# Raw rows into the first projections, a split first search and a new slot order in the opening of a two-layer decoder trunk

## The chip, the cores and the metric

One core of one Trainium2 chip runs the whole kernel in one launch. The metric is device time in microseconds (us), from the first to the last instruction of the core with what lies around them; lower is better. The engines named below are TensorE (PE), VectorE (DVE), ScalarE (ACT), GpSimd (POOL) and SyncE (SP). SP issues the loads of dense weights, GpSimd issues the gathers of expert rows.

## The reference, cut to what matters

One sequence of 256 tokens with 1024 features, everything in float32. Layer 0 is a gated short convolution and an expert layer (PEER); layer 1 is an attention and another expert layer.

```python
def rmsnorm(x, g):
    y = xf * lax.rsqrt(jnp.mean(xf * xf, axis=-1, keepdims=True) + RMS_EPS)
    return y * g

def short_conv_mixer(xn, w_in, conv_k, w_out):
    b_gate, c_gate, h = jnp.split(xn @ w_in, 3, axis=-1)
    u = c_gate * h
    conv = sum over 3 taps of shifted u * conv_k[i]
    return (b_gate * conv) @ w_out

def one_chunk(xc):                       # 128 tokens of the expert layer
    q = (xc @ w_query).reshape(C, 8, 2, 128)
    s = einsum('chpd,hpnd->chpn', q, subkeys)
    s1, i1 = top_k(s[:, :, 0], 16); s2, i2 = top_k(s[:, :, 1], 16)
    cand = s1[..., :, None] + s2[..., None, :]
    top_s, top_c = top_k(cand, 16)
    idx = i1[top_c // 16] * 128 + i2[top_c % 16]
    act = gelu(einsum('chkd,cd->chk', u_tbl[idx], xc))
    coef = softmax(top_s) * act
    return einsum('chk,chkd->cd', coef, v_tbl[idx])
```

Of each token and head 16 rows of 4 KB are fetched from the table u and 16 from the table v. That makes 2 layers x 2 chunks x 8 heads x 32 = 1024 gathers of 128 rows, 0.524 MB each.

## The kernel before, in words

The 256 tokens are two chunks of 128, one token per partition. A **step** is one head of one chunk: 16 u rows, dot products with the normed token on VectorE (`dot_group`, L1526), gelu and gate on ACT, coefficients (L1545), seven of eight v rows summed on TensorE with diagonal matrices (`combine`, L815), the eighth added by VectorE (`add_row`, L1517). A step has two groups of eight rows. There are eight buffers for u rows and eight for v rows; GpSimd (`gather_pair`, L632 to L664) issues, group by group, eight u gathers and then eight v gathers. Each u gather waits for the dot that used its buffer (`dot_done`), each v gather for the row sum that used it (`v_used`, `v_added`). VectorE's `find_experts` (L1473 to L1502) turns the scores of the next step into 16 row numbers.

The opening has to compute chunk 0's convolution mixer before the first scores. `conv_w_in` is read in twelve blocks of 1 MB (four groups j of 256 columns, three parts each: h, c gate, b gate, that is part 2, 1, 0). `to_features` (L709) multiplies one block, 16 matmuls recorded as 32 instructions. Then come four blocks of `conv_w_out` (`out_half`, L778), the add into the stream h (`add_mixer`, L1450), the norm, the transposition, the query of head 0 and its scores. Chunk 1's convolution reads the same twelve blocks once more, in the order `LATER` = groups 1, 2, 3, 0; the first three groups stand ahead of the first weighted sum, the last one behind it.

Weights have no memory of their own in the opening. `w_place` is a list of places: 0 to 2 are the ring, 3 to 10 are pairs of u and v row buffers (3 is u0 and u1, 10 is v6 and v7), 11 to 14 are kept blocks, 15 and 16 are scores of chunks 1 and 0, 17 is `soft_diag`, 18 is `gain_ffnT`. `EARLY_SLOTS` (L369) gives the place of each block in the order in which SP loads them; SP (L579 to L595) waits, before it loads a block into a used place, until the last product that reads the earlier block is done (`wait_freed`), and all later loads stand behind that wait. GpSimd waits in the same way for weights held in its row buffers (`early_weights_used`, L625). The blocks are: convolution 0 to 5, subkeys, convolution 6 to 11, output 0 to 3, queries of heads 0 to 7.

TensorE, ACT and VectorE each run a hand-written order: `fills` (L65 and following) is the sequence of PSUM banks that TensorE fills and who empties them, and an order on one engine that waits holds up everything behind it on that engine. On TensorE the order after chunk 0's output is: convolution (chunk 1, group 1, part 2), transposed subkeys, transposed norm, query 0, scores 0, the other eight parts of chunk 1's groups 1, 2 and 3, query 1, scores 1, and then the weighted sums of step 0.

Of the kernel before, what the change touches and what calls it, by code (L numbers as in the profile page):

```python
# [29 lines left out]
P = 128  # L30
# [10 lines left out]
GROUP = 8  # L41


def trunk(nc, x, norm_mix, norm_ffn, conv_w_in, conv_kernel, conv_w_out, norm_kv, w_kv,
# [48 lines left out]
    fill("act", "side", "vectors")  # L93
    for j in range(NB):
        if j < CH:
            for half in range(2):
                fill("dve", "side", "turn", "mix0", j, half)
        fills_of_conv(0, j)
    EARLY = LATER[0]
    fill("act", 0, "conv", 1, EARLY, 2)  # L100
    for q in range(2 * HEADS // 4):
        fill("act", (2, 3, 0, 2)[q], "subkeys", 0, q)
    for half in range(2):
        fill("act", (3, 0)[half], "turn", "ffn0", 0, half)
    fill("act", 2, "query", 0, 0, 0)
    fill("act", 3, "score", 0, 0, 0)
    fill("dve", 1, "conv", 1, EARLY, 1)
    fill("dve", 0, "conv", 1, EARLY, 0)
    for j, at in ((LATER[1], (2, 3, 2)), (LATER[2], (1, 0, 1))):
        for (part, by), bank in zip(PARTS, at):  # L110
            fill(by, bank, "conv", 1, j, part)
    fill("act", 2, "query", 0, 0, 1)
    fill("act", 3, "score", 0, 0, 1)
# [5 lines left out]
    QUERY_SLOT = {asked: i % 2 for i, asked in enumerate([(0, 0), (0, 1), AT_ONCE] + [ASKED[t] for t in sorted(ASKED)] + LAST_ASKED)}  # L119
# [249 lines left out]
    EARLY_SLOTS = [1, 2, 18, 17, 0, 3, 16, 4, 5, 6, 7, 8, 9, 11, 12, 13, 14, 15, 0, 1, 2, 11, 12, 13, 14]  # L369
# [12 lines left out]
    with ExitStack() as ctx:  # L382
# [60 lines left out]

        def work(c, part):
# [51 lines left out]
        consts = sem("consts")  # L496
        w_landed = [sem(f"w_landed{j}") for j in range(len(w_place))]
# [34 lines left out]
        def query_slot(layer, c, hd):  # L532
            return QUERY_SLOT[c, hd]
# [8 lines left out]
        def wait_input(eng, norm, c):  # L542
# [3 lines left out]
            elif norm == "ffn0" and c == 0:  # L546
                eng.wait_ge(out_added, 2)
# [23 lines left out]
        def _(sp):  # L571
            sp.dma_start(h[:, 0, :], x[0, 0:P, :]).then_inc(x_loaded[0], 16)
            sp.dma_start(vec_rows[0:2 * KT, :], norm_mix.rearrange("l (k p) -> (l k) p", p=P)).then_inc(vec_loaded, 16)
            sp.dma_start(vec_rows[2 * KT:3 * KT, :], norm_kv.rearrange("(k p) -> k p", p=P)).then_inc(vec_loaded, 16)
            sp.dma_start(vec_rows[6 * KT:7 * KT, :], norm_ffn[1].rearrange("(k p) -> k p", p=P)).then_inc(vec_loaded, 16)
            sp.dma_start(vec_rows[7 * KT:8 * KT, :], norm_final.rearrange("(k p) -> k p", p=P)).then_inc(vec_loaded, 16)
            sp.dma_start(vec_rows[8 * KT:9 * KT, :], norm_ffn[0].rearrange("(k p) -> k p", p=P)).then_inc(vec_loaded, 16)
            sp.dma_start(vec_rows[3 * KT:6 * KT, :], conv_kernel[0].rearrange("t (k p) -> (t k) p", p=P)).then_inc(vec_loaded, 16)
            for m, (w, rows, col) in enumerate(blocks):  # L579
                if m == 2:  # L580
# [25 lines left out]
        def _(pool):  # L606
# [26 lines left out]
            def gather_pair(i):  # L633

                for b in range(2):
                    n = 2 * i + b
                    pool.wait_ge(expert_ready, n + 1)
                    pool.sem_inc(slot_clear, 1)
                    for g in range(GROUPS):
                        for j in range(GROUP):  # L640
                            if not (isinstance(n, int) and n == 0 and g == 0):
# [9 lines left out]
                        for j in range(GROUP):  # L651
                            k = g * GROUP + j
                            if isinstance(n, int) and n == 0 and g == 0:
# [19 lines left out]
        def _(pe):  # L673
# [35 lines left out]
            def to_features(bank, w, xt, tokens):  # L709

                for s in range(2):
                    for k in range(KT):
                        last = nc.tensor.matmul(bank[:, s * tokens:(s + 1) * tokens], w[:, k, s * P:(s + 1) * P], xt[:, k, :],  # L713
# [3 lines left out]
            def to_tokens(bank, w, xt):  # L717

                for k in range(KT):
                    last = nc.tensor.matmul(bank, xt[:, k, :], w[:, k, :], start=(k == 0), stop=(k == KT - 1))  # L720
                return last
# [55 lines left out]
            def out_half(c, half):  # L777

                bank = take("out0", half) if c else sums[:, half, :]
                for q in range(2):  # L780
                    last = to_tokens(bank[:, q * COLS:(q + 1) * COLS], weights_of("out0", 2 * half + q),
                                     gatedT[:, :, c * P:(c + 1) * P])
                last.then_inc(bank_done if c else out_done, 1)

            def transpose_norm(norm, c):
                pe.wait_ge(normed, normed_count(norm, c))
                for half in range(2):
                    bank = take("turn", norm, c, half)
                    for q in range(4):
                        k = 4 * half + q  # L790
                        last = nc.tensor.transpose(bank[:, q * P:(q + 1) * P], normed_at(norm, c)[:, k * P:(k + 1) * P], ident[:])
                    last.then_inc(bank_done, 1)
# [4 lines left out]
            def score(layer, c, hd):  # L797
# [3 lines left out]
                for p in range(2):  # L801
                    last = nc.tensor.matmul(bank[:, p * P:(p + 1) * P], queryT[:, query_slot(layer, c, hd), p, :],  # L802
# [205 lines left out]

            pe.wait_ge(consts, 10)
# [3 lines left out]
            for half in range(2):  # L1013
                spread_half(xn_near[:, half, :], 8, half).then_inc(gain_spread, 1)


            def conv_group(c, j, parts=PARTS):
                for part, _ in parts:
                    to_features(take("conv", c, j, part), weights_of("conv", j, part), xT[:, :, c * P:(c + 1) * P], P)

            for j in range(NB):
                if j < CH:
                    transpose_norm("mix0", j)
                if j == 0:
                    wait_read(pe, "turn", "mix0", 0, 1)
                conv_group(0, j)
            wait_read(pe, "conv", 0, NB - 1, 0)
# [67 lines left out]
        def _(act):  # L1095
# [21 lines left out]
            def norm_sums(norm, c):  # L1117
# [3 lines left out]
                act.wait_ge(means, normed_count(norm, c))  # L1121
                own(nc.scalar.activation(stat[:, 2, c:c + 1], stat[:, 1, c:c + 1], ACT.Ln))
                nc.scalar.activation(stat[:, 3, c:c + 1], stat[:, 2, c:c + 1], ACT.Exp, scale=-0.5).then_inc(estimates, 1)
# [4 lines left out]

            def turned_norm(norm, c, dst):
                for half in range(2):  # L1130
                    read(("turn", norm, c, half), dst[:, 4 * half:4 * half + 4, :], by_tokens)
# [3 lines left out]
            def queries(layer, c, hd):  # L1135

                slot = query_slot(layer, c, hd)
                if last_in_slot[slot]:
# [643 lines left out]
```

## Time and profile before

| | us |
|---|---|
| median of 3 runs (1568.9 to 1569.21) | 1569.0 |
| the profiled execution | 1570.21 |
| its span, first to last instruction | 1568.5 |
| TensorE busy | 1281.0 (82%) |
| VectorE busy | 1054.7 (67%) |
| GpSimd busy | 991.2 (63%) |
| ScalarE busy | 360.6 (23%) |
| moved by DMA | 607.08 MB, mean 387 GB/s |

The page gives the span in 40 equal slices of 39.2 us and the share of each engine in it. The timeline gives instructions in order of time, several of one kind merged into one line; the stages give busy time, granted TensorE clock and DMA rate of a stretch. The chain of waits is the chain of work that ended last, followed back from the end. The chain is shared by the gathers of u rows (40% of the span), VectorE's dots (12%) and TensorE.

### The profile page before, as it was taken

To read this page: it belongs to the slowest core of one execution; us is meant where nothing else is said; L and a number is where in the kernel's file an instruction comes from. 1 tells how busy PE (TensorE), PEld (TensorE's weight loads), DVE (VectorE), ACT (ScalarE), POOL (GpSimd) and SP (SyncE) were. 2 spreads that over 40 slices of the span, in tenths; PEclk is the share of its full clock that TensorE was granted. 3 is DMA by queue.
4 is the path that set the end of the run, shared out by engine and by line. 5 is a ranking of instruction groups with operands and counts; after the bars stand their busy time and mean duration, and the time that the engine had idled before them with its cause. 6 is when DMAs were issued, how large, how long until landed. Compare 5 with 4: busy or idle time off the path is not lost.

```text
span 1568.5 us, 17306 instructions
## 1 busy us (share of the span) xinstructions
PE 1281.0 (82%) x4887; PEld 744.2 (47%) x4887; DVE 1054.7 (67%) x2478; ACT 360.6 (23%) x840; POOL 991.2 (63%) x1038
## 2 busy tenths in 40 slices
PE   8999788887778987848877798889988896666676
PEld 8996544444335554323444355645444462222232
DVE  2267677676678657758576866577687777777775
ACT  1102222221122222222221231333222222111111
POOL 0037657766776755656666674557667767777773
PEclk9999999998889998978999899999998997888888
DMA  9659999999999999999999999999999999999996
GB/s 317 194 200 389 397 400 409 404 407 407 408 409 405 373 400 406 409 397 408 403 403 404 408 401 399 405 380 409 382 405 410 409 403 409 409 408 410 410 409 267
DMA packets 197530, 607.08 MB, mean 387 GB/s; under 512 B 17548, under 2 KB 50388, under 8 KB 197460
## 3 DMA queue, kind: packets, MB, share of 16 engines
q0 software_dynamic: 147456, 536.94, 86.6%
q1 hardware_dynamic: 50004, 69.25, 12.5%
q8 instruction: 39, 0.64, 0.2%
q14 instruction: 31, 0.25, 0.0%
HBM read 605.07 MB, written 1.05 MB: 386 GB/s over the span
## 4 chain that ended last, share of the span: by engine, by line
DMA 41%; DVE 20%; PE 16%; issue 14%; POOL 5%; ACT 2%; POOLq 1%; SPq 0%; DVEq 0%; ACTq 0%
DMA rows<-in_peer_u,expert 40%; DVE rows L1526 12%; PE sums L815 6%; PE banks L713 5%; DVE h L1517 4%; POOL rows L648 4%; POOL rows L663 2%; PE banks L728 1%; PE sums L720 1%; DMA rows<-in_peer_v,expert 1%; PE sums L827 1%; PE banks L720 1%; DVE find L1466 0%; ACT xn L1120 0%; ACT soft_diag L1166 0%
## 5 line engine op out<-in xcount | busy, mean ns | idle before, releaser
L815 PE MATMUL sums<-rows,soft_diag 128*128 128x512 f32 x1764 | 855.1, 645 | 248.5 <-ACT soft_diag L1166 246.8
L1526 DVE SCALAR_TENSOR_TENSOR rows<-rows,xn_near 128x1024 f32<-128x1024 f32 x512 | 608.1, 1218 | 301.9 <-DMA rows<-in_peer_u,expert 296.1
L815 PEld LDWEIGHTS sums<-rows,soft_diag 128*128 128x128 f32 x1764 | 360.2, 208 | 711.9 <-issue 499.0
L663 POOL DMA_INDIRECT rows<-in_peer_v,expert x512 | 502.4, 981 | 307.4 <-issue 112.5
L648 POOL DMA_INDIRECT rows<-in_peer_u,expert x512 | 486.7, 951 | 249.7 <-issue 215.4
L1158 ACT ACTIVATE gelu<-dots 128x8 f32<-128x8 f32 (+1 forms) x65 | 13.5, 208 | 698.4 <-DVE rows L1526 698.3
L1166 ACT ACTIVATE soft_diag<-ident,coef 128x128 f32<-128x128 f32 x446 | 137.4, 388 | 28.9 <-DVE coef L1545 28.9
L1517 DVE SCALAR_TENSOR_TENSOR h<-rows,coef,h 128x1024 f32<-128x1024 f32 x63 | 80.7, 1281 | 0.0
L713 PE MATMUL banks<-xT,wring 128*128 128x128 f32 x608 | 74.7, 285 | 6.1 <-DMA wring<-in_attn_w_q 4.3
L713 PEld LDWEIGHTS banks<-xT,wring 128*128 128x128 f32 x608 | 73.6, 201 | 10.5 <-issue 7.5
L1112 ACT ACTIVATE scores<-banks 128x256 f32<-128x256 f32 (+1 forms) x46 | 20.8, 456 | 205.4 <-PE banks L802 103.0
L1158 ACT ACT_TABLE_LOAD x41 | 52.6, 1283 | 0.7
L713 PE MATMUL banks<-xT,rows 128*128 128x128 f32 x448 | 50.4, 275 | 0.0
L713 PEld LDWEIGHTS banks<-xT,rows 128*128 128x128 f32 x448 | 50.2, 192 | 0.0
L1595 DVE SCALAR_TENSOR_TENSOR soft_diag<-banks,soft_diag 128x512 f32<-128x512 f32 (+1 forms) x8 | 7.7, 958 | 60.0 <-ACT soft_diag L1191 60.0
L1526 DVE DVE_READ_ACCUMULATOR rows<-rows,xn_near 128x1 f32 x512 | 42.1, 82 | 0.0
L1150 ACT ACT_TABLE_LOAD x31 | 39.8, 1283 | 0.5
L728 PE MATMUL banks<-gain_ffnT,wring 128*128 128x128 f32 x256 | 29.8, 276 | 1.5 <-ACT gain_ffnT L1112 1.5
L728 PEld LDWEIGHTS banks<-gain_ffnT,wring 128*128 128x128 f32 x256 | 29.3, 192 | 3.4 <-ACT gain_ffnT L1112 2.0
L713 PEld LDWEIGHTS banks<-xT,wkept 128*128 128x128 f32 x256 | 29.4, 192 | 1.4 <-issue 1.4
L728 PEld LDWEIGHTS banks<-xT,wring 128*128 128x128 f32 x256 | 29.4, 192 | 1.3 <-issue 1.0
L728 PE MATMUL banks<-xT,wring 128*128 128x128 f32 x256 | 29.7, 276 | 0.0
(159 smaller groups left out, 950.0 us busy)
## 6 DMA issues: line engine op xcount, KB each, us to landing
wring<-in_w_kv SPq DMA_DIRECT2D x14, 1024.0 KB, 16.5
wring<-in_peer_w_query SPq DMA_DIRECT2D x8, 1024.0 KB, 13.5
rows<-in_peer_u,expert POOLq DMA_INDIRECT x512, 12.0
rows<-in_peer_v,expert POOLq DMA_INDIRECT x512, 12.0
wkept<-in_peer_w_query SPq DMA_DIRECT2D x8, 1024.0 KB, 16.8
rows<-in_conv_w_in SPq DMA_DIRECT2D x7, 1024.0 KB, 11.8
wring<-in_attn_w_q SPq DMA_DIRECT2D x7, 1024.0 KB, 17.1
wkept<-in_conv_w_out SPq DMA_DIRECT2D x4, 1024.0 KB, 11.9
```

Of the source, the lines that this page charges most:

```text
L648: pool.indirect_dma_start(u_row[j], None, u_table, bass.IndirectOffsetOnAxis(ap=expert[b][:, k:k + 1], axis=0)).then_inc(u_landed[j], 16)
L663: pool.indirect_dma_start(v_row[j], None, v_table, bass.IndirectOffsetOnAxis(ap=expert[b][:, k:k + 1], axis=0)).then_inc(v_landed[j], 16)
L713: last = nc.tensor.matmul(bank[:, s * tokens:(s + 1) * tokens], w[:, k, s * P:(s + 1) * P], xt[:, k, :], start=(k == 0), stop=(k == KT - 1))
L720: last = nc.tensor.matmul(bank, xt[:, k, :], w[:, k, :], start=(k == 0), stop=(k == KT - 1))
L728: last = nc.tensor.matmul(bank[:, s * P:(s + 1) * P], w[:, k, s * P:(s + 1) * P], xt[:, kh * KT // 2 + k, :], start=(kh == 0 and k == 0 an ...
L815: last = nc.tensor.matmul(sums[:, half, :], diag[:, k % GROUP, :], v_row[k % V_SLOTS][:, half * 512:(half + 1) * 512], start=(first and k ...
L1112: nc.scalar.activation(dst, view(banks[:, fills[n][1], :]), ACT.Copy, scale=scale).then_inc(bank_read["act"], 1)
L1150: nc.scalar.activation(gate[b][:], top[b][:], ACT.Exp, bias=negmax[:, b:b + 1], accum_out=gate_sum[:, b:b + 1]).then_inc(gate_done, 1)
L1158: nc.scalar.activation(gelu[b][:, ks], dots[b][:, ks], ACT.Gelu).then_inc(gelu_done, 1)
L1166: nc.scalar.activation(diag[:, j, :], ident[:], ACT.Copy, scale=coef[b][:, k:k + 1]).then_inc(diag_ready, 1)
L1517: nc.vector.scalar_tensor_tensor(out=h[:, chunk, :], in0=v_row[BY_PE], scalar=coef[b][:, g * GROUP + BY_PE:(g + 1) * GROUP], in1=h[:, chun ...
L1526: nc.vector.scalar_tensor_tensor(out=u_row[j], in0=u_row[j], scalar=1.0, in1=xn_near[:, :, :].rearrange("p a d -> p (a d)"), op0=ALU.mult, ...
```

## The change

What it does, in the order of the opening:

- SP no longer loads the small norm vectors; ACT's queue does. The second chunk of x is loaded behind four blocks of weights and not two.
- TensorE runs two matmuls on the constant -1 as soon as it is set. Chunk 0's raw rows are transposed and multiplied; the norm's factor of each token is put in behind: `factor` (a matmul of -1 with a diagonal of the factors, negated) multiplies the convolution's result, `factor_sq` the part h (which VectorE now reads). Chunk 1 is transposed ahead of group 2 and not of group 1.
- The first output product starts before the last group's gating is done and waits for it at its last two steps.
- After the output: the stream's halves are scaled by the norm's gain and transposed one after the other; `first_query` multiplies them half by half, and the norm factor is put into the scores (`scored` with a scale). Only one quarter of the subkeys is turned ahead of the first query, the third and fourth only around query 1. The convolution part that stood ahead of the first query stands behind it.
- `first_experts` hands out the first eight row numbers before it looks for the other eight; GpSimd waits for each eight apart. The first v gathers go in the order 6, 7, 0 to 5.
- The subkeys are loaded behind `conv_w_out`, and `EARLY_SLOTS` is another list.
- VectorE runs four and four dots of the first group around chunk 1's group 1, and the coefficients before group 2.

```diff
-    EARLY_SLOTS = [1, 2, 18, 17, 0, 3, 16, 4, 5, 6, 7, 8, 9, 11, 12, 13, 14, 15, 0, 1, 2, 11, 12, 13, 14]
+    EARLY_SLOTS = [1, 2, 18, 3, 4, 5, 6, 7, 8, 9, 17, 0, 11, 12, 13, 14, 16, 15, 0, 1, 2, 11, 12, 13, 14]
...
         for part, _ in PARTS:
             stream_whole(conv_w_in[0], part * D + j * COLS, ("conv", 1, j, part), "conv", j, part)
-        if j == 1:
-            stream_whole(peer_subkeys[0], None, ("subkeys", 0, 3), "subkeys", 0)
     for q in range(NB):
         stream_whole(conv_w_out[0], q * COLS, ("out0", q // 2), "out0", q)
+    stream_whole(peer_subkeys[0], None, ("subkeys", 0, 3), "subkeys", 0)
...
-                    pool.wait_ge(expert_ready, n + 1)
+                    opening = isinstance(n, int) and n == 0
+                    pool.wait_ge(expert_ready, 1 if opening else n + 2)
                     pool.sem_inc(slot_clear, 1)
                     for g in range(GROUPS):
+                        if opening and g:
+                            pool.wait_ge(expert_ready, 2)
...
-                        for j in range(GROUP):
+                        for j in (6, 7, 0, 1, 2, 3, 4, 5) if opening and g == 0 else range(GROUP):
...
+            pe.wait_ge(consts, 5)
+            for n in (4, 2):
+                nc.tensor.matmul(sums[:, 0, 0:n * P], minus1[:], minus1[:].unsqueeze(1).to_broadcast([P, n, P]), start=True, stop=True)
...
+            pe.wait_ge(x_loaded[0], 16)
             for half in range(2):
-                spread_half(xn_near[:, half, :], 8, half).then_inc(gain_spread, 1)
...
+                transpose_half("mix0", 0, half, h[:, 0, :])
+            spread_half(xn_near[:, 0, :], 8, 0).then_inc(gain_spread, 1)
+            wait_read(pe, "turn", "mix0", 0, 0)
+            conv_group(0, 0, RAW_PARTS[:1], ("turn", "mix0", 0, 1))
+
+            pe.wait_ge(normed, normed_count("mix0", 0))
+            nc.tensor.matmul(take("factor")[:, 0:P], minus1[:], factor_diag, start=True, stop=True).then_inc(bank_done, 1)
+            conv_group(0, 0, RAW_PARTS[1:])
+            spread_half(xn_near[:, 1, :], 8, 1).then_inc(gain_spread, 1)
...
-            conv_group(1, LATER[0], PARTS[:1])
-            transpose_subkeys(0)
-            transpose_norm("ffn0", 0)
-            wait_read(pe, "turn", "ffn0", 0, 1)
-            query(0, 0, 0)
+            pe.wait_ge(scaled, 1)
+            transpose_half("ffn0", 0, 0, xn)
+            transpose_subkeys(0, [0])
+            pe.wait_ge(scaled, 2)
+            transpose_half("ffn0", 0, 1, xn)
+            first_query()
+            transpose_subkeys(0, [1])
             score(0, 0, 0)

-            conv_group(1, LATER[0], PARTS[1:])
-            for j in LATER[1:3]:
+            wait_read(pe, "turn", "mix0", 1, 1)
+            for j in LATER[:3]:
                 conv_group(1, j)
+            transpose_subkeys(0, [2])
             query(0, 0, 1)
+            transpose_subkeys(0, [3])
             score(0, 0, 1)
...
+            wait_filled(act, "conv", 1, LATER[2], 1)
+            weigh(0, 0, 0)
+            turned_subkeys(0, [2])
             queries(0, 0, 1)
-            weigh(0, 0, 0)
+            turned_subkeys(0, [3])
             scored(0, 0, 1)
...
+                if c == 0:
+                    wait_read(dve, "factor")
+                    wait_filled(dve, "conv", c, j, 2)
+                    nc.vector.tensor_tensor(conv_h[:, j % 2, :, at], bank_of("conv", c, j, 2)[:, 0:2 * n].rearrange("p (s t) -> p s t", s=2),
+                                            factor_sq.unsqueeze(1).to_broadcast([P, 2, P]), ALU.mult).then_inc(bank_read["dve"], 1)
...
+                if c == 0:
+                    need(mark(nc.vector.tensor_tensor(y, y, factor.unsqueeze(1).to_broadcast([P, 2, P]), ALU.mult)))
...
             wait_read(dve, "score", 0, 0, 0)
-            find_experts(0, 0, 0, 0)
-
-
+            first_experts()
+
+
+            near(0)
+            dot_group(0, 0, 0, range(4))
             conv_group(1, LATER[0])
-            near(0)
-            dot_group(0, 0, 0, range(3))
+            dot_group(0, 0, 0, range(4, GROUP))
+            coefficients(0, 0, 0)
             conv_group(1, LATER[1])
-            dot_group(0, 0, 0, range(3, GROUP))
-            coefficients(0, 0, 0)
             conv_group(1, LATER[2])
             wait_read(dve, "score", 0, 0, 1)
             find_experts(1, 1, 1, 0)
```

## Rows read from the trace of the kernel before

**Rows 1.** The page's strip of bytes moved, 40 slices of the span:

```profile
GB/s 317 194 200 389 397 400 409 404 407 407 408 409 405 373 400 406 409 397 408 403 403 404 408 401 399 405 380 409 382 405 410 409 403 409 409 408 410 410 409 267
```

**Rows 2.** Stages of 10 us: length, busy time (instructions) by engine, clock, DMA share, GB/s:

```profile
90.00:100.00 10.00, 10.00 (x92) 10.00 (x91) 7.46 (x23) 0.67 (x3) 3.94 (x4) 1.00 0.56 180
100.00:110.00 10.00, 10.00 (x92) 10.00 (x92) 7.50 (x18) 0.38 (x1) 5.76 (x7) 1.00 1.00 354
110.00:120.00 10.00, 7.82 (x67) 7.44 (x66) 5.42 (x12) 2.58 (x6) 6.55 (x7) 1.00 0.86 304
120.00:130.00 10.00, 10.00 (x24) 4.41 (x24) 9.49 (x39) 1.71 (x6) 7.50 (x8) 1.00 1.00 387
130.00:140.00 10.00, 10.00 (x78) 8.89 (x77) 9.93 (x19) 3.35 (x5) 7.57 (x8) 1.00 1.03 408
140.00:150.00 10.00, 10.00 (x43) 5.93 (x42) 4.82 (x15) 2.37 (x8) 7.50 (x8) 1.00 1.04 394
```

**Rows 3.** Timeline, TensorE's opening: start, duration, operation, number of instructions, idle before:

```profile
5.03 0.31 PE L1012 MATMUL banks<-ident,vec_rows 48*128 48x48 f32 x1 [5.03 <-DMA vec_rows<-in_conv_kernel]
5.27 3.78 PE L855 MATMUL xn_near<-vec_rows,ident 72*128 72x128 f32 x16
8.84 1.91 PE L791 MATMUL banks<-ident,value 128*128 128x128 f32 x8
11.54 9.72 PE L713 MATMUL banks<-xT,wring 128*128 128x128 f32 x64 [0.78 <-DVE xT L1446]
```

**Rows 4.** Chain of waits, convolution and output products: start, duration, what:

```profile
58.45 14.08 PE sums L720 x64
...
84.69 32.17 PE banks L713 x288
```

**Rows 5.** Timeline, from the output product to the first row numbers:

```profile
72.57 0.69 DVE L1456 TENSOR_TENSOR h<-sums,h 128x512 f32<-128x512 f32 x1 [6.21 <-PE sums L720]
...
83.98 0.71 PE L802 MATMUL banks<-subT,soft_diag 128*128 128x128 f32 x4 [0.47 <-ACT soft_diag L1112]
...
84.73 0.38 ACT L1112 ACTIVATE scores<-banks 128x256 f32<-128x256 f32 x1 [0.80 <-PE banks L802]
...
88.94 0.43 DVE L1464 MAX8 top<-find 128x8 f32<-128x256 f32 x1
...
93.91 0.17 DVE L1502 TENSOR_SCALAR expert<-expert_f 128x16 uint32<-128x16 f32 x1
```

**Rows 6.** Timeline, gathers 1, 17, 33 and one behind a wait; the first dot:

```profile
95.15 1.22 POOL L648 DMA_INDIRECT rows<-in_peer_u,expert  x1 [92.18 <-issue]
...
99.97 1.22 DVE L1526 SCALAR_TENSOR_TENSOR rows<-rows,xn_near 128x1024 f32<-128x1024 f32 x1 [2.20 <-DMA rows<-in_peer_u,expert]
...
119.06 0.93 POOL L648 DMA_INDIRECT rows<-in_peer_u,expert  x1 [0.30 <-issue]
...
139.01 0.94 POOL L648 DMA_INDIRECT rows<-in_peer_u,expert  x1 [0.30 <-DVE rows L1526]
...
203.32 0.94 POOL L663 DMA_INDIRECT rows<-in_peer_v,expert  x1 [8.85 <-PE sums L815]
```

**Rows 7.** Query loads: the first's issue, its landing (85 to 95), two (135 to 150):

```profile
88.30 0.37 SPq L594 DMA_DIRECT2D wring<-in_peer_w_query  x1
...
wring<-in_peer_w_query SPq DMA_DIRECT2D x1, 1024.0 KB, 5.3
...
wring<-in_peer_w_query SPq DMA_DIRECT2D x2, 1024.0 KB, 22.3
```

**Rows 8.** Stages as in group 2, granted clock in the opening and around 195:

```profile
10.00:20.00 10.00, 9.22 (x59) 8.82 (x58) 2.92 (x8) 1.94 (x5) 0.00 (x0) 1.00 1.09 356
...
190.00:200.00 10.00, 10.00 (x43) 8.48 (x43) 0.69 (x1) 1.54 (x6) 3.56 (x4) 0.81 1.03 404
```

**Rows 9.** Timeline, TensorE: weighted sums, output product of chunk 1 after a pause:

```profile
119.74 12.28 PE L815 MATMUL sums<-rows,soft_diag 128*128 128x512 f32 x28 [1.70 <-ACT soft_diag L1166]
...
189.56 9.29 PE L720 MATMUL banks<-wkept,value 128*128 128x256 f32 x32 [6.56 <-DVE h L1459]
```

More of the change, by code:

```diff
@@ L442, in trunk @@
         kvT, mixT = xT[:, :, 0:P], xT[:, :, P:T]
+        first_queryT = [xn[:, 2 * P * i:2 * P * (i + 1)].rearrange("p (s t) -> p s t", t=P) for i in range(2)]
+        factor_diag, factor, factor_sq = (find[:, P * i:P * (i + 1)] for i in range(3))
         def work(c, part):
@@ L781, in out_half, with transpose_half @@
                     last = to_tokens(bank[:, q * COLS:(q + 1) * COLS], weights_of("out0", 2 * half + q),
-                                     gatedT[:, :, c * P:(c + 1) * P])
+                                     gatedT[:, :, c * P:(c + 1) * P], last_group=(c == 0 and half + q == 0))
                 last.then_inc(bank_done if c else out_done, 1)
+            def transpose_half(norm, c, half, src):
+                bank = take("turn", norm, c, half)
+                for q in range(4):
+                    k = 4 * half + q
+                    last = nc.tensor.transpose(bank[:, q * P:(q + 1) * P], src[:, k * P:(k + 1) * P], ident[:])
+                last.then_inc(bank_done, 1)
             def transpose_norm(norm, c):
@@ L787, in transpose_norm, with first_query @@
                 for half in range(2):
[L788 to L792, printed above, removed]
+                    transpose_half(norm, c, half, normed_at(norm, c))
+            def first_query():
+                bank, w = take("query", 0, 0, 0), weights_of("query", 0, 0)
+                for kh in range(2):
+                    wait_read(pe, "turn", "ffn0", 0, kh)
+                    for s in range(2):
+                        for k in range(kh * KT // 2, (kh + 1) * KT // 2):
+                            last = nc.tensor.matmul(bank[:, s * P:(s + 1) * P], w[:, k, s * P:(s + 1) * P], xT[:, k, 0:P],
+                                                    start=(s == 0 and k == 0), stop=(k == KT - 1), skip_group_check=True)
+                last.then_inc(bank_done, 1)
             def query(layer, c, hd):
@@ L1120, in norm_sums, with turned_subkeys, turned_half, turned_norm @@
                 nc.scalar.activation(normed_at(norm, c), h[:, c, :], ACT.Square, accum_out=stat[:, 0, c:c + 1]).then_inc(squares, 1)
+                estimate(norm, c)
+            def turned_subkeys(layer, quarters=range(2 * HEADS // 4)):
+                for j in quarters:
+                    read(("subkeys", layer, j), subT[:, 4 * j:4 * j + 4, :], by_tokens)
+            def turned_half(norm, c, half, dst):
+                read(("turn", norm, c, half), dst[:, 4 * half:4 * half + 4, :], by_tokens)
+            def turned_norm(norm, c, dst):
+                for half in range(2):
+                    turned_half(norm, c, half, dst)
+            def estimate(norm, c):
                 act.wait_ge(means, normed_count(norm, c))
@@ L1316, in conv_group, with half_squares @@
                      lambda bank: bank[:, 0:2 * P].rearrange("p (s t) -> p s t", s=2))
[L1318 to L1326 removed]
+            def half_squares(half):
+                act.wait_ge(out_added, half + 1)
+                if half:
+                    act.wait_ge(half_squared, 1)
+                nc.scalar.activation(find[:, :], h[:, 0, half * 512:(half + 1) * 512], ACT.Square,
+                                     accum_out=stat[:, 5 * half, 0:1]).then_inc(squares if half else half_squared, 1)
+            half_squares(0)
+            turned_half("ffn0", 0, 0, xT[:, :, 0:P])
+            turned_subkeys(0, [0])
+            half_squares(1)
+            turned_half("ffn0", 0, 1, xT[:, :, 0:P])
+            estimate("ffn0", 0)
             queries(0, 0, 0)
+            turned_subkeys(0, [1])
             scored(0, 0, 0)
[L1329 removed]
+            for j in LATER[:2]:
+                conv_group(1, j)
             gates(0, 0)
```

208 lines of the change are left out of this document (129 added, 79 removed).

## Prediction

> **What bounds the kernel now.** The first view to read is the strip of bytes moved [rows 1]: from the fourth of its 40 slices on it stands near 400 GB/s to the end, whatever the engines do. Only the second and third slices (39 to 118 us) stand near 200. So from about 95 us the kernel is bound by the DMA engines that fetch the expert rows (1024 gathers of 0.524 MB each, 537 MB), and the rest is bound by how early and how unbroken that stream runs. A change in the opening is worth what it moves the **bytes delivered**, not what it moves one engine. The second view is the stages [rows 2]: from 90 to 140 us 1.80 + 3.54 + 3.04 + 3.87 + 4.08 = 16.3 MB arrive, and afterwards 3.94 MB in each 10 us. The third is the opening as instructions [rows 3 to 6]: TensorE is the chain until the first scores, VectorE's search follows, and GpSimd then issues gathers.
>
> I call E the end of the 64 output matmuls of chunk 0. Before, E is 58.45 + 14.08 = 72.5 [rows 4], the first scores are in SBUF at 85.1 [rows 5], the first gather goes out at 95.15, the 17th (group 1 of step 0) at 119.06 and the 33rd (step 1) at 139.01 [rows 6].
>
> **Opening of TensorE.** Raw rows are transposed, so the chain squares, estimate, scaling goes off the path. TensorE still needs the vectors: transposed at 5.03 as now (their loads go out on ACT's queue at about the times SP's did), 0.24; eight transpositions 1.9; half of the 16 spread matmuls 1.9 [rows 3]. The first convolution matmul comes at 9.1 and not at 11.54. Its weights are issued some 2 us earlier; a lone megabyte lands in 5.3 [rows 7], that is by 7. From 9.1: twelve parts of 32.17/9 = 3.57 [rows 4] are 42.9; the other spread half, now at the quick pace, 0.95; the second chunk's transpositions 1.0; the new factor matmul, not shown before, between 0.1 (one transposition's share) and 0.5, taken 0.3; 14.1 for the output. The wait of 0.6 before the output matmuls goes, because only their last two k-steps need the last group. The first 64 matmuls took 9.72 where the pace gives 7.15 [rows 3]: 2.6 of slowness while the granted clock reads 1.00 [rows 8], with the spread and transpositions just ahead of it. It may vanish or stay: 0 to 2.6, taken 1.3. E = 9.1 + 42.9 + 0.95 + 1.0 + 0.3 + 1.3 + 14.1 = **69.6** (68.3 to 70.9), 2.9 earlier. VectorE's two extra multiplications per group (0.4 each, priced by its 256-column maximum of 0.43 [rows 5]) lie under 10.7 us of TensorE work per group: nothing, and if that cover went, 0.8 per group.
>
> The Trainium skill (TensorE: Matmul & The Clock Gate, "Part 1: The HAM clock gate") says the array starts at 1.2 GHz and gets 2.4 only after sustained work. By that rule the two added matmuls at 2 us could open it before the convolution, and the whole sum would come out 1.3 lower; the trace speaks against a sure gain, since TensorE worked nearly without pause from 5.03 to 10.75 and was still slow.
>
> **E to the first gather.** Before 22.6. Gone are the convolution part ahead of the query (3.57) and three subkey transpositions from the path. New order: add 0.69 and scale 0.69 of the second half [rows 5], the scale priced as the add, transpose 0.5, query 3.6 (the second half is copied under the first half's matmuls), copy 0.4, score 0.7, copy 0.4, handovers 0.3: scores at E + 7.3, against E + 12.6. ACT's squares and estimate lie under the query; if not, up to 0.5. The search takes 3.8 to the candidates and 5.2 from there to the last write (88.94 to 94.08), and GpSimd starts 1.07 later [rows 5, 6]. Handing out eight first leaves out one maximum and one index search (0.95) and halves three 512-column passes (each priced as the 0.69 of the add: 0.8 saved with their overlap): first gather at E + 7.3 + 8.3 = E + 15.6 = 85.2, 10 earlier.
>
> **Slots.** Gathers are issued every (139.01 - 119.06)/16 = 1.247 [rows 6]. Before, the first 16 took 23.9 instead of 19.95, stopped four times by weights still held in their slots. The new order frees one pair per convolution part from E + 10.4 on, and the free pair v6, v7 is filled first: 4.0 of stalls go. The 17th gather is at 105.2, **13.9 earlier** (2.9 + 5.3 + 1.75 + 4.0).
>
> **What the new slot order costs.** The weights of query (0,1) go to slot 0. Before, slot 0 held block 4 (group 1, second part), done at 88.1, so the load went out at 88.3 [rows 7] into an idle DMA, 25 us before use. After, slot 0 holds block 11, the last of the nine chunk-1 parts ahead of that same query. SP, with everything else behind it, waits for E + 6.9 + 9 x 3.57 + about 0.6 (a bank that VectorE frees only after four dots) = E + 39.7 = 109.3, and TensorE's very next work is that query. Behind TensorE's wait stand score (0,1) and the first weighted sums; behind those, GpSimd's group-1 v gathers (they wait for v_used) and VectorE's second search. GpSimd can issue 24 gathers, until about 114, and then stops.
>
> When does the load land? Alone 5.3, under the full stream 22.3 [rows 7], so 114.6 to 131.6 from the ends. What is nearest is the account of bytes: 24 gathers and this load are 13.6 MB; from the first gather before, 0.8 MB came in 4.85 us, 3.54 in the next 10 [rows 2], the remaining 9.3 at 395 GB/s need 23.5. So all has landed 38.4 after the first gather: **Q = 123.6**. At 354 GB/s throughout it would be 126.
>
> After Q: query 3.6, subkeys and score 1.1, and 2.2 for a slow TensorE after 14 idle us: the 32 matmuls at 189.56, after 6.56 idle, took 9.29 and not 7.04, at a granted clock of 0.81 [rows 4, 8, 9]. Sums start at Q + 6.9, one row takes 12.28/7 = 1.75 [rows 9], v gathers run from Q + 8.7. The eighth waits for VectorE: scores Q + 7.4, search 8.9, four dots 4.6, the added row 1.2, taken as a dot [rows 5, 6]: Q + 22.1. The 33rd gather is at Q + 23.5 = 147, 8 later than before, and by then the DMA has run dry.
>
> **Sum.** A gather's data flow some 2.3 after issue (the first landed 4.8 after issue, one gather's time at 395 GB/s and the first instruction's extra taken off). At Q + 24.6 = 148.2 the full stream resumes with 31 gathers and one load delivered: 17.3 MB. The kernel before had these at 140 + (17.3 - 16.4)/0.394 = 142.2. That is 6.0 later, against 13.9 earlier where the stream opens: 20 are lost in the hole. The rest is DMA bound: 6.0 carries to the end. TensorE enters the later slots 10 later, which the queue covers: while GpSimd stood 8.85 until 203.3 [rows 6] the DMA still ran full [rows 8]. By then 72 gathers and seven loads were issued, 45.1 MB, and 16.4 + 63.3 us at 0.397 = 41.5 had arrived: 9 us of work outstanding. The profiled run took 1570.2, span 1568.5; the median is 1569.0, 1.2 below it. Span 1574.5; time 1569.0 + 6.0 = **1575.0**.
>
> **Rivals.** *B, faster: the load is served ahead of the gathers.* If Q = 114.6 the same account gives 9.0 less, -3.0: **1566.0**. It decides at Q = 117.6, where the change is worth nothing. For it: two queues share the DMA engines, and only some nine gathers are outstanding at 109. Against: 22.3 under the stream. The Trainium skill (DMA: Bandwidth & Descriptors, "Anatomy of one DMA") gives 2.0 us plus bytes over 436 GB/s, an estimate of 4.4 us for this load; were it to hold here, the result would be 1565. *C, even: Q near 117 to 120,* and E at its low end: 1568 to 1571. *D, worse: the queue runs out around 200.* TensorE is 10 late and the stream only 6; were the 9 us of outstanding work not there, up to 5 more: **1580**. *E, the change doesn't do what it says:* the first gather stays near 95 because the halves' handovers eat the gain. Then the hole has about the same end, as the nine parts would still end ten later than the load's old issue: 1577.
>
> **How the numbers follow.** Forecast 0.50, B 0.16, C 0.17, D 0.09, E 0.08. The unknowns give the forecast's own range: E -1.3 to +1.3, Q to +2.5 or -3, slow clock 0 to 2.2: 1569 to 1579. Eight in ten reach into B: 1564.5 to 1580.5. A measurement of this kernel tells 0.2%, 3.1 us, from no change: faster 0.17, same 0.19, slower 0.64.
>
> **What the profile after would show.** Right: first gather near 85, the 17th near 105, no stalls between; SP's load of wring from peer_w_query issued near 109; TensorE idle some 14 before query (0,1), then long matmuls; GpSimd idle from about 114 to 132; two windows of 10 us between 120 and 150 far below 390 GB/s; the same rate as now from 150 on. Wrong: that load lands within 8 us; the query's weights are waited for by nobody; or a new dip after 150.

## The result, and the profile after

The changed kernel takes **1577.7 us** (median, 1576.2 to 1578.6) against 1569.1 for the kernel before on the same chip: ratio 1.0056, 95% interval 1.0045 to 1.0067. It is 8.7 us slower; 1575.0 was forecast. Its profiled execution took 1578.5 with a span of 1576.8, against 1568.5.

The page's strip of bytes moved. The second slice (39 to 79 us) is idle as before; new is the fourth (118 to 158 us), at 206 where [rows 1] has 389:

```profile
GB/s 331 178 273 206 400 396 408 407 406 404 408 409 409 402 399 407 407 398 408 403 397 405 399 394 399 404 404 409 380 405 409 410 393 409 409 409 408 408 407 282
```

The stages of 10 us, columns as in [rows 2]:

```profile
90.00:100.00 10.00, 10.00 (x92) 10.00 (x91) 6.48 (x11) 0.67 (x3) 7.56 (x9) 1.00 0.91 326
100.00:110.00 10.00, 10.00 (x92) 10.00 (x92) 8.21 (x24) 3.19 (x8) 7.56 (x9) 1.00 1.03 411
110.00:120.00 10.00, 1.71 (x16) 1.47 (x14) 3.69 (x13) 1.43 (x4) 6.07 (x7) 0.83 1.03 402
120.00:130.00 10.00, 2.40 (x11) 2.43 (x12) 0.00 (x0) 0.00 (x0) 0.00 (x0) 0.50 0.60 224
130.00:140.00 10.00, 9.87 (x42) 7.13 (x41) 3.62 (x19) 1.45 (x3) 1.15 (x2) 0.82 0.03 7
140.00:150.00 10.00, 10.00 (x42) 5.83 (x41) 9.72 (x25) 0.00 (x0) 5.40 (x6) 1.00 0.84 279
150.00:160.00 10.00, 10.00 (x80) 9.04 (x79) 8.14 (x19) 5.71 (x13) 6.47 (x7) 1.00 0.94 326
```

Up to 120 us the change does what it is built for: 11.4 MB in three stages against 8.4. Then the stream dries up: 224 GB/s, then 7, and it comes back thin (279 and 326). VectorE and ACT do nothing at all from 120 to 130, GpSimd neither.

The chain of waits through the hole (start, duration, what) names the reason:

```profile
58.30 13.83 PE sums L727 x64
...
79.11 32.17 PE banks L718 x288
111.30 16.17 DMA wring<-in_peer_w_query
127.60 6.69 PE banks L718 x32
...
135.54 12.02 PE sums L837 x28
```

After the nine convolution parts the chain is one weight load, issued at 111.30 and landed at 127.47, then query 1 at a slow pace, then the row sums. The SP queue and the DMA view (100 to 112 us) have the same load, which went out at 88.3 before [rows 7]; the last row is TensorE's query 1 behind its wait:

```profile
111.30 43.80 SPq L593 DMA_DIRECT2D wring<-in_peer_w_query  x3
...
wring<-in_peer_w_query SPq DMA_DIRECT2D x1, 1024.0 KB, 16.2
...
127.60 6.69 PE L718 MATMUL banks<-xT,wring 128*128 128x128 f32 x32 [15.90 <-DMA wring<-in_peer_w_query]
```

The timeline of scores, row numbers and gathers 1, 17, 24, 25, 32 and 33; lines 651 and 666 are the u and v gathers:

```profile
79.21 0.47 ACT L1147 ACTIVATE scores<-banks,stat 128x256 f32<-128x256 f32 x1 [0.21 <-PE banks L824]
...
86.80 0.17 DVE L1579 TENSOR_SCALAR expert<-expert_f 128x8 uint32<-128x8 f32 x1
...
88.03 1.09 POOL L651 DMA_INDIRECT rows<-in_peer_u,expert  x1 [85.07 <-issue]
...
108.13 0.94 POOL L651 DMA_INDIRECT rows<-in_peer_u,expert  x1 [0.30 <-issue]
...
116.96 0.94 POOL L651 DMA_INDIRECT rows<-in_peer_u,expert  x1 [0.30 <-issue]
138.07 0.93 POOL L666 DMA_INDIRECT rows<-in_peer_v,expert  x1 [20.18 <-PE sums L837]
...
151.70 0.94 POOL L666 DMA_INDIRECT rows<-in_peer_v,expert  x1 [2.40 <-DVE h L1631]
152.94 0.94 POOL L651 DMA_INDIRECT rows<-in_peer_u,expert  x1 [0.30 <-issue]
```

Gather 1 is 7.1 us earlier than in [rows 6], gather 17 10.9 earlier, gather 33 13.9 later. Between the 24th and the 25th GpSimd stands idle for 20.18 us, released by the row sums.

The most useful table is my own sum over the stages (20 us each, rates times length): the time at which a kernel has received so many MB. The column after a kernel's time is its lead (+) or lag (-) on the kernel before.

```
MB received   before   after         e3            e9            e6            e10
30            123.8    116.4 +7.4    113.1 +10.7   118.3  +5.5   111.8 +12.0   111.5 +12.3
40            149.0    160.4 -11.4   155.7  -6.7   143.5  +5.5   140.7  +8.3   137.4 +11.6
160           445.8    456.9 -11.1   453.0  -7.2   440.1  +5.7   437.2  +8.6   434.0 +11.8
200           547.4    555.4  -8.0   553.8  -6.4   540.4  +7.0   536.7 +10.7   534.0 +13.4
590           1513.4   1522.7 -9.3   1518.2 -4.8   1506.2 +7.2   1502.6 +10.8  1499.5 +13.9
```

What a kernel has at 40 MB it still has at 160 MB, 300 us later, within 0.5: the rest is DMA bound, as forecast. Between 160 and 200 MB the changed kernel gets back 3 us on the kernel before, and the others of the table gain 0.8 to 2.1; more on that below.

### The profile page after: what moved, and what is told of

It is laid out like the page before. It is cut to its first block, busy times and chain, and to the rows that moved or that the text cites. A ratio compares the mean times of both kernels' runs of the same rounds, so it can differ in the third digit from the quotient of the medians.

```text
span 1576.8 us, 17354 instructions
## 1 busy us (share of the span) xinstructions
PE 1286.4 (82%) x4893; PEld 750.0 (48%) x4893; DVE 1057.4 (67%) x2495; ACT 360.9 (23%) x840; POOL 990.1 (63%) x1038
## 4 chain that ended last, share of the span: by engine, by line
DMA 36%; PE 23%; DVE 21%; issue 13%; POOL 4%; ACT 2%; POOLq 1%; ACTq 0%; DVEq 0%
DMA rows<-in_peer_u,expert 33%; DVE rows L1640 12%; PE sums L837 9%; PE banks L718 7%; DVE h L1631 4%; POOL rows L651 3%; PE banks L735 2%; DMA wring<-in_attn_w_q 2%; POOL rows L666 1%; PE banks L727 1%; DMA wring<-in_peer_w_query 1%; PE sums L727 1%; DMA rows<-in_peer_v,expert 1%; DVE find L1540 1%; PE banks L744 0%
## 5 line engine op out<-in xcount | busy, mean ns | idle before, releaser
L718 PE MATMUL banks<-xT,wring 128*128 128x128 f32 x608 | 78.9, 294 | 21.7 <-DMA wring<-in_peer_w_query 15.9
L718 PEld LDWEIGHTS banks<-xT,wring 128*128 128x128 f32 x608 | 77.8, 210 | 26.0 <-issue 25.9
L735 PEld LDWEIGHTS banks<-xT,wring 128*128 128x128 f32 x256 | 29.4, 192 | 1.2 <-issue 1.0
L718 PE MATMUL banks<-xT,wkept 128*128 128x128 f32 x256 | 29.7, 275 | 0.0
## 6 DMA issues: line engine op xcount, KB each, us to landing
wring<-in_peer_w_query SPq DMA_DIRECT2D x8, 1024.0 KB, 13.9
```

Of the source, the lines that this page charges most:

```text
L735: last = nc.tensor.matmul(bank[:, s * P:(s + 1) * P], w[:, k, s * P:(s + 1) * P], xt[:, kh * KT // 2 + k, :], start=(kh == 0 and k == 0 an ...
```

## The experiments

The theory was the slot: query 1's weights must wait for the last part ahead of the same query. The first rival was the order: the moved convolution part and the other order of dots keep TensorE late by themselves.

**e1: the old place for these weights.** In the changed kernel only the list of places is changed.

```diff
-    EARLY_SLOTS = [1, 2, 18, 3, 4, 5, 6, 7, 8, 9, 17, 0, 11, 12, 13, 14, 16, 15, 0, 1, 2, 11, 12, 13, 14]
+    EARLY_SLOTS = [1, 2, 18, 17, 0, 3, 4, 5, 6, 7, 8, 9, 11, 12, 13, 14, 16, 15, 0, 1, 2, 11, 12, 13, 14]
```

> The changed kernel with one thing undone: query 1's weights go back to a place that block 4 (group 1, second part) frees, by the old list of places for the convolution blocks. Theory of the slot: SP issues the load of query 1's weights near 86, into an idle DMA, and they are there long before 111; TensorE's pause of 16 us before query 1 goes; the first gathers wait for u0 and u1 until 90 and are stopped at each pair by 3.57 us per part, so that the 17th goes out near 113.5 and not at 108.1; time about 1563.5, 5.5 below the kernel before and 14 below the changed one. Rival of the order: the moved convolution part and the other order of dots keep TensorE late by themselves; then a pause of 10 us or more before query 1 stays and the time stays above 1572.

Measured: 1567.2 against 1569.2, ratio 0.9988 (0.9978 to 0.9997). The loss of 8.7 is gone, and TensorE goes into query 1 at 115.51 without a wait, so the list of places carries the loss. The size was missed: 2.0 gained and not 5.5. The timeline of TensorE in e1 shows a new wait:

```profile
102.62 12.61 PE L718 MATMUL banks<-xT,rows 128*128 128x128 f32 x96 [2.06 <-DVE soft_diag L1766]
```

and gather 17 goes out at 118.5. e9 takes that up.

**e2: the late slot alone, in the kernel before.**

```diff
-    EARLY_SLOTS = [1, 2, 18, 17, 0, 3, 16, 4, 5, 6, 7, 8, 9, 11, 12, 13, 14, 15, 0, 1, 2, 11, 12, 13, 14]
+    EARLY_SLOTS = [1, 2, 18, 17, 9, 3, 16, 4, 5, 6, 7, 8, 0, 11, 12, 13, 14, 15, 0, 1, 2, 11, 12, 13, 14]
```

> The kernel before with one part of the change alone: block 4 (group 1, second part) goes to the place of v4 and v5, block 11 (group 3, last part) to place 0 of the ring, so that query 1's weights can be loaded only after the last of chunk 1's parts ahead of query 1. Theory of the slot: the load goes out near 113 and lands 16 later, near 129; query 1 takes 6.7 us on a slow clock, the first weighted sum starts near 137 and not at 119.7, the stream runs dry and resumes near 154: 12 to 13 slower than before, 1581. Rival of the order: the place of these weights is worth only what TensorE waits longer for them beside a full queue of gathers, and the DMA-bound rest takes it back: under 1572.

Measured: 1580.3, ratio 1.0077 (1.0057 to 1.0098), 11.1 slower. TensorE's timeline in e2:

```profile
128.13 5.17 PE L713 MATMUL banks<-xT,wring 128*128 128x128 f32 x32 [15.42 <-DMA wring<-in_peer_w_query]
```

The load went out at 112.75 and took 15.3. With nothing else of the change in place, the late slot costs 11 us. The rival of the order falls.

**e3: the norm vectors back on SP's queue.** The six small loads are issued by SP behind the first rows of x, as before.

```diff
             sp.dma_start(h[:, 0, :], x[0, 0:P, :]).then_inc(x_loaded[0], 16)
+            sp.dma_start(vec_rows[0:2 * KT, :], ...)      and five more
...
-            act.dma_start(vec_rows[0:2 * KT, :], ...)     and five more
```

> The changed kernel with the six loads of norm vectors back on SP's queue ahead of the weights. Theory: TensorE's start waits for these vectors (landed at 8.6 where the kernel before had them at 5.0, since on ACT's queue they share the DMA engines with weights): first transposition near 5, output products of chunk 0 end 2.5 to 3.5 earlier, first gather near 85, and all of it carries to the end: 1574.5. Rival: the first megabyte of weights now comes 2 us later and takes the vectors' place as the last arrival, or the hole before query 1 swallows the start: within 1 us of the changed kernel, 1577.

Measured: 1574.9, ratio 1.0039 (1.0026 to 1.0051), 2.8 below the changed kernel. TensorE's first instructions in the changed kernel (the chain's row for the last of these loads ahead of them) and then in e3:

```profile
3.24 5.35 DMA vec_rows<-in_conv_kernel
...
8.72 0.31 PE L1037 MATMUL banks<-ident,vec_rows 48*128 48x48 f32 x1 [4.15 <-DMA vec_rows<-in_conv_kernel]
...
12.43 4.58 PE L718 MATMUL banks<-xT,wring 128*128 128x128 f32 x32
```

```profile
5.34 0.31 PE L1043 MATMUL banks<-ident,vec_rows 48*128 48x48 f32 x1 [0.77 <-DMA vec_rows<-in_conv_kernel]
...
9.05 4.50 PE L724 MATMUL banks<-xT,wring 128*128 128x128 f32 x32
```

The last small load took 1.78 in the kernel before, 2.08 in e3 and 5.35 beside the megabytes of weights. With it back, the convolution begins at 9.05: the 9.1 of my sum. The output product ends at 68.7, 3.5 earlier, of which 2.8 is left at the end.

**e4 and e8: the slow clock by itself.** Matmuls whose result nobody reads keep TensorE at work in the pause; e4 has 14 of them, e8 19.

```diff
             transpose_subkeys(0, [2])
+            for _ in range(14):
+                nc.tensor.matmul(sums[:, 0, :], minus1[:], minus1[:].unsqueeze(1).to_broadcast([P, 4, P]), start=True, stop=True)
             query(0, 0, 1)
```

> The changed kernel with 14 matmuls of 512 columns on the constant -1 on TensorE in the wait for query 1's weights (about 12 us of work, into a PSUM bank that nobody reads), to price the slow clock behind the pause by itself. Theory: query 1 takes 3.7 and not 6.7 us, the first row sums start 3 to 4 us earlier, the end comes 3 to 4 earlier: 1574. Rival: the slow clock is no part of the loss, since the eighth v gather waits for VectorE's search anyway and the stream resumes with it: under 1 us. If the pause ends before the 14 matmuls do, it costs the difference.

Measured: 1578.0, ratio 1.0055 (1.0038 to 1.0072). This decided nothing, because 14 were too few, as TensorE's timeline in e4 shows:

```profile
111.57 12.18 PE L1076 MATMUL sums<-minus 128*128 128x512 f32 x28
127.98 6.54 PE L718 MATMUL banks<-xT,wring 128*128 128x128 f32 x32 [4.23 <-DMA wring<-in_peer_w_query]
```

After 4.23 idle us query 1 is as slow as after 15.90, and the granted clock is 0.84 in 120 to 130 and 0.81 in 130 to 140.

> As e4_busy_wait but with 19 matmuls of 512 columns, 16.5 us of work, which leaves TensorE no pause before query 1's weights land (with 14 it still paused 4.2 us and the granted clock fell again). Theory: query 1 takes 3.7 and not 6.7 us, the row sums start 3 to 4 earlier, the last v gather of the group, which waits for VectorE's search behind the same scores, too: 3 below the changed kernel, 1574.5. Rival: the slow clock costs nothing at the end: 1577 to 1578.

Measured: 1576.1, ratio 1.0044 (1.0029 to 1.0060), 1.6 below the changed kernel, which is near the noise: the two intervals overlap, and so do the executions (1575.3 to 1578.0 against 1576.2 to 1578.6). TensorE's query in e8, then GpSimd's 25th gather, then a stage for the granted clock:

```profile
128.04 3.81 PE L718 MATMUL banks<-xT,wring 128*128 128x128 f32 x32
...
135.62 0.94 POOL L666 DMA_INDIRECT rows<-in_peer_v,expert  x1 [17.87 <-PE sums L837]
...
120.00:130.00 10.00, 9.93 (x36) 5.22 (x35) 0.00 (x0) 0.00 (x0) 0.00 (x0) 1.00 0.61 229
```

The clock stays at its upper level (2.4 GHz) where the changed kernel had 0.50 in that stage (1.2 GHz). The query takes 3.81 and not 6.69, and the gathers resume 2.45 earlier. The 40 MB mark is reached 2.8 us earlier (157.6). So by these traces the slow clock was worth 3 us in the hole. At 160 MB e8 is 2.4 ahead of the changed kernel, at 200 MB nothing, at 590 MB 1.9.

**e5: a better list of places.** Block 3, the first that chunk 1 frees, gets place 0, the row pairs follow in the order in which they are freed, and block 11 gets `soft_diag`.

```diff
-    EARLY_SLOTS = [1, 2, 18, 3, 4, 5, 6, 7, 8, 9, 17, 0, 11, 12, 13, 14, 16, 15, 0, 1, 2, 11, 12, 13, 14]
+    EARLY_SLOTS = [1, 2, 18, 0, 3, 4, 5, 6, 7, 8, 9, 17, 11, 12, 13, 14, 16, 15, 0, 1, 2, 11, 12, 13, 14]
...
-            wait_filled(act, "conv", 1, LATER[2], 1)
+            wait_filled(act, "conv", 1, LATER[2], 0)
             weigh(0, 0, 0)
```

> The changed kernel with another list of places: place 0 of the ring goes to block 3, the first that chunk 1 frees, the row pairs follow in the order in which parts free them, and place 17 (soft_diag) goes to block 11; ACT's first weighing waits for that last part and not for the one ahead of it. Theory of the slot: query 1's weights are asked for near 83 into an idle DMA, the pause goes, and unlike in e1_old_place the pairs u0,u1 to u4,u5 are free in time: first gather near 88, the 17th near 110, no wait of TensorE for VectorE's bank: 1560 to 1561, 8 below the kernel before. Rival: the parts of the opening are good for what e1_old_place showed and no more, since something else (weights of later queries, the later weighing) takes the lead back: 1566 to 1568.

Measured: 1563.3, ratio 0.9966 (0.9954 to 0.9978): 5.9 below the kernel before, not 8. The load goes out at 83.28. The missing part is, as e10 will show, in two waits of TensorE for banks, read late by VectorE, which sat waiting for ACT's gelu (VectorE's row first, then TensorE's):

```profile
112.11 0.16 DVE L1656 RECIPROCAL gate_inv<-gate_sum 128x1 f32<-128x1 f32 x1 [4.95 <-ACT gelu L1203]
...
113.02 0.63 PE L870 MATMUL banks<-ident,scores 128*128 128x128 f32 x4 [1.19 <-DVE soft_diag L1766]
115.21 3.84 PE L718 MATMUL banks<-xT,wring 128*128 128x128 f32 x32 [1.56 <-DVE value L1788]
```

**e6: e5 and e3 together.**

> The list of places of e5_first_freed and the norm vectors' loads on SP as in e3_vectors_on_sp. Theory: the two are independent, the start is 3.5 us earlier and all of it carries, as it did with the hole in place: 3 below e5_first_freed, 1557 to 1558. Rival: without the hole TensorE's parts set the pace of the first sixteen gathers and some of the 3.5 is lost: under 1.5 below e5_first_freed.

Measured: 1560.0, ratio 0.9946 (0.9932 to 0.9959), 3.3 below e5, where e3 gained 2.8. The two add up.

**e7: e6 without the split search.** `find_experts(0, 0, 0, 0)` in place of `first_experts()`, and GpSimd waits once.

> e6_first_freed_vectors with the first search undone: find_experts hands out all 16 row numbers at once, as in the kernel before. Theory: the first gather goes out 1.75 later; places are then free, so nothing hides it: 1 to 2 above e6_first_freed_vectors. Rival: the first gathers are held by the pairs' convolution parts anyway, and the split search is worth nothing: within 0.5.

Measured: 1562.3, ratio 0.9957 (0.9943 to 0.9971), 2.3 above e6 (the executions of the two overlap a little). That is near the 1.75 us of the search, but in part for another reason: gather 1 goes out only 1.1 later (85.44 against 84.36), since the scores happen to come 0.6 earlier in this run, and query 1, with a third short wait ahead of it, takes 5.32 and not 3.84.

**e9: e1 with chunk 1's group 1 ahead of the first dots.**

```diff
             near(0)
-            dot_group(0, 0, 0, range(4))
             conv_group(1, LATER[0])
+            dot_group(0, 0, 0, range(4))
             dot_group(0, 0, 0, range(4, GROUP))
```

> e1_old_place with one more thing changed: VectorE works chunk 1's group 1 off ahead of the first four dots, so that TensorE's bank comes free before the dots and not behind them. It gained 2.0 against the kernel before where I expected 5.5, and its TensorE waited 2.06 us at 102.6 for VectorE's read of that bank, which held back the freeing of the v buffers. Theory: that wait is part of the missing gain: TensorE doesn't wait at 102, the 17th gather goes out at 116 and not at 118.5, time 1565. Rival: the parts' own pace of 3.57 us per pair of buffers is all of it: no change, 1567.

Measured: 1563.4, ratio 0.9970 (0.9958 to 0.9981), 3.7 below e1. TensorE's wait at 102 is gone, gather 17 goes out at 113.89 and not at 118.52, and the time is the 1563.5 that I had expected of e1 without seeing that VectorE's four dots stand ahead of a bank that TensorE needs. In the changed kernel the first dots come early enough to hide it.

**e10: e6 with the coefficients behind groups 2 and 3.**

```diff
-            coefficients(0, 0, 0)
             conv_group(1, LATER[1])
             conv_group(1, LATER[2])
+            coefficients(0, 0, 0)
```

> e6_first_freed_vectors with VectorE's coefficients of the first group behind chunk 1's groups 2 and 3. There TensorE waited 1.2 and 1.6 us for banks that VectorE, itself waiting for ACT's gelu, freed late, and the stream ran at 322 and 327 GB/s between 120 and 140 behind the late row sums. Theory: query 1 and the row sums come near 2.7 earlier and the thin stretch shrinks: 1 to 3 below e6_first_freed_vectors, 1557 to 1559. Rival: the row sums' own pace of 1.75 per row makes the thin stretch: within 0.5 of 1560.

Measured: **1557.1**, ratio 0.9926 (0.9912 to 0.9939), 2.9 below e6. Both waits are gone: query 1 starts at 107.42 and not at 110.95.

**e11: e10 with the added row ahead of step 0's second group of dots.**

```diff
-                    if late and j == GROUP // 2:
+                    if late and j == (0 if isinstance(n, int) and (n, g) == (0, 1) else GROUP // 2):
                         add_row(*late)
```

> e10_coefficients_last with VectorE's added row of group 0 ahead of the first dot of group 1, not behind the fourth, in step 0 alone: the eighth v gather waits for it and all of step 1's gathers stand behind. Theory: the eighth v gather comes some 3 us earlier, 1 to 3 below e10. Rival: TensorE's seventh row sum then ends last, or the later dots hold the u gathers back by as much: within 0.5.

Measured: 1556.7, ratio 0.9926 (0.9913 to 0.9940), 0.4 below e10: no difference that these runs can tell. Gather 33 is 2.0 earlier, but at 160 MB only 0.7 of it is left (433.3 against 434.0). e10 and e11 beat both kernels: 12 us below the one before, 21 below the changed one.

## Why the prediction was right or wrong

Direction and mechanism were right: the slot, not the order, makes the hole (e1, e2), and what is lost there carries. The size, 6.0, was almost a third too small. It would have been further off but for luck: the hole was mis-sized by more (11.4 and not 6.0), and 3 us came back in a place that the forecast didn't look at. Without them the time would have been near 1580.5, outside the forecast's own 1569 to 1579. By its own steps:

| step | forecast | measured |
|---|---|---|
| first convolution matmul | 9.1 | 12.43 |
| E, end of the output product | 69.6 | 72.1 |
| scores | E + 7.3 | E + 7.6 |
| first gather | E + 15.6 | E + 15.9 |
| gather 17, stalls before it | E + 35.6, none | E + 36.0, none |
| load of query 1's weights issued | E + 39.7 | E + 39.2 |
| landed: Q | E + 54.0 | E + 55.4 |
| slow clock on query 1 | 2.2 | 3.1 |
| 25th gather | Q + 8.7 | Q + 10.6 |
| 33rd gather | Q + 23.5 | Q + 25.4 |
| stream resumes, against before | 6.0 later | 11.4 later (at 40 MB) |
| end | 6.0 later | 8.7 later |

**The term that was mis-sized is E, the end of the output product.** I wrote that the vectors are "transposed at 5.03 as now (their loads go out on ACT's queue at about the times SP's did)". The issue times were right, the landing was not: 8.6. That is 3.3 us at the convolution's start. Behind it 0.8 came back: 0.3 in the output product (13.83 and not 14.1), the rest in the convolution, most of it in the slow first part, where I had 1.3 of slowness and it was 0.9. The two added matmuls, which by the prediction could take that slowness away, did not do it alone: the first part takes 4.58 us in the changed kernel and 4.50 in e3, where TensorE had stood idle for only 0.77 us after them, and the later parts take 3.74. E came 0.4 before the kernel before's and not 2.9; e3 measures 3.5 at E and 2.8 at the end for it.

**The landing** was worked out from bytes and not from either end of 5.3 and 22.3, and that held to 1.4 us of Q. The load itself took 16.2 where my sum had 14.3. Rival B (load served first, Q = E + 45) was wrong. The stream's last gather, issued at 116.96, landed 11.3 later, within 1 us of the load. The estimate of 4.4 us that stands beside rival B doesn't hold here: 5.3 alone, 16.2 beside the stream. The Trainium skill (DMA: Bandwidth & Descriptors, "Anatomy of one DMA") gives its formula for GpSimd's path, while this load is SP's.

**Behind Q** my sum was 1.9 short: 0.9 in the query's clock, 0.3 in handovers, and 0.8 from the first row sum's start to the 25th gather, which takes 2.53 (135.54 to 138.07) where I had one row's 1.75. That last part isn't the clock: in e8, at a granted clock of 1.00, it also takes 2.53 (133.09 to 135.62). The three shortfalls together (2.5 + 1.4 + 1.9 = 5.8) put the resumption at 11.8 and it was 11.4. That fit is in part a cancellation. The 2.3 us from a gather's issue to its data doesn't follow from its own terms (4.8 less 1.33 less the 0.28 by which the first gather's instruction is longer is 3.2), and behind the 25th gather the DMA engines start 1.5 after the issue. And the stream comes back thin, 279 and 326 GB/s from 140 to 160, where my sum had it full from 148.2.

**What the sum lacked** is the 3 us given back between 160 and 200 MB; without it the change would have cost 11 to 12. The forecast had everything after 150 us carry unchanged. Why they come back is argued in the last section and not shown. Rival D, a second dry spell near 200 us, did not occur: the DMA rate of the changed kernel is 395 to 400 GB/s from 180 to 220 us.

**Rival E** (the first gather stays near 95) did not occur: it came 7.1 us earlier, and that gain was spent behind the 24th gather. Its 1577 is nearer to the 1577.7 than my 1575.0, for a mechanism that isn't there.

## What to carry to other kernels

When buffers are shared by weights and later data, write down for each load which instruction frees its place and which instruction first needs it; if the first stands just ahead of the second on the same engine, that engine waits for the load's whole landing time, and beside a full stream that was 16.2 us and not the 5.3 of an idle DMA. In a DMA-bound kernel score a change by the time at which so many bytes have arrived, not by when the first of them is asked for: here the stream began 7 us earlier and ended 9 later.

Small loads on which the first instruction waits go ahead of the large ones, not beside them.

## What the runs showed of the hardware that I had not expected

**Small loads beside large ones.** The 12 KB load of the convolution's taps landed 1.78 us after its issue when it stood in SP's queue ahead of the weights, and 5.35 us after it on ACT's queue with the first megabytes of weights on SP's. e3 moves the loads to the other queue and ahead of the weights at once, so it doesn't tell the queue from the order. The Trainium skill (DMA: Bandwidth & Descriptors, "Issuing engines are not separate DMA queues") says that loads of all engines run on the same DMA engines and interleave, so that issuing on several engines saves only the time that it takes to start a transfer; the row agrees, and here the change of queue and order together cost more than it saved.

**How little idle time costs the clock.** In e4 TensorE paused 4.23 us, in the changed kernel 15.90, and the next 32 matmuls took 6.54 and 6.69. Without a pause, in e8, they took 3.81. The granted clock from 128 to 134 us is 0.53 in the changed kernel, 0.52 in e4 and 1.00 in e8, that is about 1.2 GHz in the first two and 2.4 GHz in the third. It also fell after the pause of 2.56 us that the next paragraph shows.

**Three microseconds change hands far from the edit.** Near 500 us TensorE pauses shortly in every kernel, and whether its clock falls there differs. TensorE's timeline of the kernel before, then a stage of it, then both of the changed kernel:

```profile
500.80 1.68 PE L791 MATMUL banks<-ident,xn 128*128 128x128 f32 x8 [2.56 <-ACT scores L1112]
502.27 13.30 PE L815 MATMUL sums<-rows,soft_diag 128*128 128x512 f32 x28
...
515.00:520.00 5.00, 5.00 (x44) 4.76 (x43) 4.55 (x21) 2.96 (x9) 3.41 (x4) 1.00 0.91 326
```

```profile
510.26 1.06 PE L797 MATMUL banks<-ident,xn 128*128 128x128 f32 x8 [1.33 <-ACT scores L1147]
511.16 12.18 PE L837 MATMUL sums<-rows,soft_diag 128*128 128x512 f32 x28
...
525.00:530.00 5.00, 5.00 (x48) 5.00 (x47) 4.48 (x21) 3.42 (x9) 3.78 (x5) 1.00 1.03 410
```

The kernel before pauses 2.56 us, its granted clock then reads 0.50 from 502 to 504, it transposes and sums at a slower pace, and its DMA rate falls to 326 GB/s behind it; the changed one pauses 1.33, its clock stays at 1.00, it keeps the pace, and its DMA rate doesn't fall. The other traces divide in the same way. The three kernels whose stream is 11 us or more late at 40 MB (the changed one, e2, e4) pause 1.33 to 1.65 us, sum in 12.18, and no 5 us between 490 and 545 falls below 383 GB/s. The other ten pause 2.56 to 4.27 us, sum in 12.69 to 14.35, and their lowest 5 us are between 298 and 370 GB/s. e8, only 2.8 us ahead of the changed kernel at 40 MB, is one of the ten (2.58 us, 13.29, 333 GB/s), and there its lead is gone. So in these thirteen traces the dip goes with how late the opening left the kernel. No run changed this stretch by itself: that the slow passage makes the dip is argued from these rows, not shown, and why the pause is shorter in the late kernels stays open.
